# Eight-core hybrid trunk: padded rows of the weight scratch, and a new static order of mixer and MLP blocks

**Profile.** How to read it: one execution, slowest core, us unless ns; L and a number is a source line. 1 busy time by engine, 2 the same in 40 slices (tenths; PEclk the granted TensorE clock), 3 DMA queues, 4 the chain that set the end, 5 groups by cost and what they waited for, 6 DMA issues and landing times.

```text
span 2786.1 us, 53590 instructions; the slowest of 8 cores (2745.4 to 2786.1 us)
## 1 busy us (share of the span) xinstructions
PE 2514.8 (90%) x16249; PEld 1431.7 (51%) x16249; DVE 1515.4 (54%) x3176; ACT 1332.4 (48%) x3322; POOL 811.3 (29%) x1284
## 2 busy tenths in 40 slices
PE   3758999999999999998999999989898779999898
PEld 1435666655555455554555555545554445555454
DVE  0424555655655576655456564545465445567556
ACT  2535555555556433554454534454356555543312
POOL 2423222333333201433333312222344554420000
PEclk7879999999999999999789999999999899999999
DMA  9957456577567976699447662253225322245622
GB/s 163 150 108 173 170 146 184 164 175 185 145 133 146 227 229 205 149 204 168 133 121 180 176 236 79 99 179 136 93 96 177 121 84 76 59 121 164 200 99 95
DMA packets 178963, 414.14 MB, mean 149 GB/s; under 512 B 73136, under 2 KB 109152, under 8 KB 164448
## 3 DMA queue, kind: packets, MB, share of 16 engines
q1 hardware_dynamic: 159408, 334.44, 36.7%
q0 software_dynamic: 19280, 76.29, 19.8%
HBM read 405.04 MB, written 143.65 MB: 197 GB/s over the span
## 4 chain that ended last, share of the span: by engine, by line
PE 66%; DMA 10%; ACT 9%; issue 6%; DVE 5%; POOL 3%; SPq 0%; ACTq 0%; DVEq 0%; POOLq 0%
PE MB L1197 17%; PE MB L1205 17%; PE FB L977 14%; PE BB L1110 5%; DMA wu<-w_ub 2%; DMA x<-xacc 1%; DMA w_in_sb<-w_in 1%; PE FB L998 1%; DMA hp<-hst 1%; PE BB L982 1%; PE FB L1022 1%; POOL ft L1834 1%; PE FB L1024 1%; PE MB L1007 1%; ACT uT L1450 1%
## 5 line engine op out<-in xcount | busy, mean ns | idle before, releaser
L1197 PE MATMUL MB<-hTm,wu 128*128 128x384 bf16 (+4 forms) x4608 | 716.0, 301 | 49.8 <-DMA hTm<-hp 33.3
L1205 PE MATMUL MB<-wd,uT 128*128 128x512 bf16 (+1 forms) x2880 | 736.9, 386 | 21.6 <-DVE xacc L1689 10.5
L1689 DVE SCALAR_TENSOR_TENSOR xacc<-MB,r2t,xacc 128x512 f32<-128x512 f32 (+1 forms) x720 | 531.6, 745 | 155.8 <-PE MB L1205 144.7
L977 PE MATMUL FB<-w_in_sb,hT 128*128 128x512 bf16 (+1 forms) x2504 | 578.3, 376 | 41.7 <-DMA w_in_sb<-w_in 32.0
L1682 DVE TENSOR_TENSOR uT<-uT 128x384 bf16<-128x384 bf16 (+4 forms) x576 | 261.8, 456 | 602.4 <-ACT uT L1450 599.7
L1197 PEld LDWEIGHTS MB<-hTm,wu 128*128 128x128 bf16 x4608 | 426.1, 99 | 280.3 <-issue 75.4
L1450 ACT ACTIVATE uT<-MB 128x384 bf16<-128x384 f32 (+4 forms) x576 | 244.9, 427 | 521.8 <-PE MB L1197 519.9
L1205 PEld LDWEIGHTS MB<-wd,uT 128*128 128x128 bf16 (+1 forms) x2880 | 269.9, 100 | 292.7 <-issue 61.1
L977 PEld LDWEIGHTS FB<-w_in_sb,hT 128*128 128x128 bf16 x2504 | 246.4, 100 | 300.5 <-issue 91.4
L1230 ACT ACTIVATE ft<-FB,sstat 128x512 f32<-128x512 f32 x135 | 92.7, 687 | 247.0 <-PE FB L977 246.4
L1110 PE MATMUL BB<-w_o_sb,tq 128*128 128x512 bf16 x720 | 175.5, 389 | 6.2 <-ACT tq L1375 6.0
(11 more groups left out here) (210 smaller groups left out, 3457.1 us busy)
## 6 DMA issues: line engine op xcount, KB each, us to landing
wu<-w_ub SPq DMA_DIRECT2D x136, 512.0 KB, 4.7
wd<-w_db SPq DMA_DIRECT2D x68, 1024.0 KB, 5.8
X<-x SPq DMA_DIRECT2D x53, 512.0 KB, 5.0
xp<-X SPq DMA_DIRECT2D x45, 512.0 KB, 3.3
xacc<-xp SPq DMA_DIRECT2D x43, 512.0 KB, 5.7
w_ub<-w_up POOLq DMA_DIRECT2D x40, 512.0 KB, 11.4
w_db<-w_dn POOLq DMA_DIRECT2D x20, 1024.0 KB, 18.2
x<-xacc SPq DMA_DIRECT2D x32, 512.0 KB, 5.0
```

Source lines behind the costliest of these rows:

```text
L977: ins = e.matmul(FB[fb % 2][:, 0:c1 - c0], lhsT=hT[:, kc, :], rhs=w_in_sb[gi][:, kc, :], start=(kc == 0), stop=(kc == 7))
L1197: ins = e.matmul(MB[m % 3][:, 0:ntok], lhsT=wu[:, kc, f0:f0 + 128], rhs=hTm[:, kc, s['c0']:s['c0'] + ntok], start=(kc == 0), stop=(kc == 7))
L1205: ins = e.matmul(MB[m % 3][0:np_, :], lhsT=uT[s['ui']][:, fc, s['off']:s['off'] + np_], rhs=wd[:, fc, half * 512:(half + 1) * 512], start= ...
L1689: e.scalar_tensor_tensor(out=xh, in0=MB[m % 3][0:np_, :], scalar=r2t[0:np_, t['g']:t['g'] + 1], in1=xh, op0=ALU.mult, op1=ALU.add).then_in ...
```

**Old kernel.**

| what | value |
|---|---|
| time, median of 3 | 2811.49 us (2777.14 to 3087.37) |
| the profiled execution's own time | 2787.12 us |
| span of its slowest core (core 5) | 2786.1 us (cores: 2745.4 to 2786.1) |
| PE / DVE / ACT / POOL busy | 2514.8 / 1515.4 / 1332.4 / 811.3 us |
| chain that ended last | PE 66%, DMA 10%, ACT 9%, issue 6%, DVE 5%, POOL 3% |
| granted TensorE clock, mean per core | 0.952 to 0.968 |
| DMA | 414.14 MB, mean 149 GB/s |

**Reference program.**

```python
def mixer(h, k_prefix, v_prefix, s0, ...):
    proj = jnp.einsum('bld,de->ble', h, w_in_l)          # 1024 -> 2816
    q_a, k_a, v_a, q_h, f_h, i_h, g_h = jnp.split(proj, splits, axis=-1)
    ...
    att_out = window_attention(q_a, k_full, v_full, n_prefix_valid, sinks_l)
    ...
    o, S_fin = hgrn2_recurrence(q_in, k_in, v_in, log_f, s0)
    gate = jax.nn.silu(g_h.astype(jnp.float32)).reshape(B, L, HG_HEADS, HG_DV)
    hg_out = (rms_norm(o, out_norm_l) * gate).reshape(B, L, HG_VAL_WIDTH)
    mix = jnp.concatenate([att_out, hg_out], axis=-1)
    return mix, new_k, new_v, S_fin

def trunk(...):
    for l in range(DEPTH):
        h = rms_norm(x, attn_norm[l])
        mix, nk, nv, ns = mixer(h, ...)
        x = x + jnp.einsum('ble,ed->bld', mix, w_o[l])
        h = rms_norm(x, mlp_norm[l])
        u = jnp.square(jax.nn.relu(jnp.einsum('bld,df->blf', h, w_up[l])))   # 1024 -> 4096
        x = x + jnp.einsum('blf,fd->bld', u, w_down[l])                      # 4096 -> 1024
    return rms_norm(x, final_norm), ...
```

**Change tried.** The scratch of the bf16 weights gets rows of 2048 elements followed by 128 unused ones, where it was contiguous; a row is read and written as 4096 bytes out of 4352. The nine MLP groups go from 3, 3, 5, 6, 5, 6, 5, 6, 6 to 3, 4, 4, 5, 6, 6, 5, 6, 6 tiles. The rates at which MLP blocks are woven into mixer steps change (in part 3, up to its sixth tile, from 0.688 to 0.49; fronts 2.061 to 1.752), and so do a few entries of `PACE`. Two front steps instead of one follow `H2S`, the weight casts per pass move a little, the next tile's x is asked for later in the sample tile (`XEARLY`), and two delays (`LATE_IN` and `LATE_X`, 3 and 4 before) become 3 and 5. `KGAP` and `BLANK` hold the values that the code had.

```diff
--- before.py
+++ after.py
@@ -28,13 +28,17 @@
 UPLEAD = 1
 KT_AFTER = 'P5'
 LEAD = 3
-FRONTS = {'KE': 1, 'H2S': 1, 'OTA': 1, 'SC': 1, 'SU': 0, 'OO': 1, 'AT': 1, 'OTH': 1, 'QE': 0, 'PV': 0, 'OW': 1}
-PACE = {'P5': 1.4, 'P0': 1.09, 'NONE': 0.37, 'KP4': 0.71, 'SJ3': 0.85, 'SPV': 1.61, 'OO': 0.6, 'KLN': 1.74, 'KT': 1.15, 'SQK': 0.76, 'AT': 1.12, 'SJ1': 1.01, 'P3': 1.02, 'BG': 0.73, 'P1': 1.07, 'KM': 0.53, 'P2': 1.04, 'SEND': 1.39, 'KP3': 1.64, 'SA': 0.21, 'KSTATS': 0.43, 'H2S': 0.95, 'OTA': 1.17, 'KU': 0.87, 'CUM': 0.91}
-XEARLY = 5
+FRONTS = {'KE': 1, 'H2S': 2, 'OTA': 1, 'SC': 1, 'SU': 0, 'OO': 1, 'AT': 1, 'OTH': 1, 'QE': 0, 'PV': 0, 'OW': 1, 'H2B': 2}
+PACE = {'P5': 1.4, 'P0': 1.09, 'NONE': 0.37, 'KP4': 0.71, 'SJ3': 0.85, 'SPV': 1.61, 'OO': 0.6, 'KLN': 1.57, 'KT': 1.15, 'SQK': 0.76, 'AT': 1.12, 'SJ1': 1.01, 'P3': 1.02, 'BG': 0.73, 'P1': 1.07, 'KM': 0.53, 'P2': 1.04, 'SEND': 1.39, 'KP3': 1.64, 'SA': 0.12, 'KSTATS': 0.69, 'H2S': 0.95, 'OTA': 1.17, 'KU': 0.31, 'CUM': 0.91, 'KE': 1.0, 'SC': 0.9, 'H2': 0.9, 'CB': 0.42, 'H2B': 1.36, 'H2T': 0.64, 'XST': 1.96, 'KET': 2.26, 'HN': 0.96, 'STATS': 1.2, 'SF': 0.9, 'OTH': 1.0}
+XEARLY = 9
 SCALE_AT, BLEND_AT = 'P5', 'BG'
-GROUPS = (3, 3, 5, 6, 5, 6, 5, 6, 6)
-CAST_RATE = (0, 1, 2, 2, 2, 1, 3, 3, 0)
+GROUPS = (3, 4, 4, 5, 6, 6, 5, 6, 6)
+CAST_RATE = (0, 1, 2, 2, 2, 2, 4, 4, 0)
 PRE = 4
+RATE = {0: 0.585, 1: 0.638, 3: 0.49, 4: 0.462, 'K': 1.048, 'S': 1.893, 'SE': 1.769, 'A': 1.637, 'F': 1.752}
+KGAP = 5
+LATE_IN, LATE_X = 3, 5
+BLANK = {'KE': 1, 'OTA': 1, 'KLN': 1}
 CASTS = ([(w, 0, p) for p in range(PRE, NPASS) for w in ('up', 'dn')] + [('in', 1, i) for i in range(6)] + [('o', 1, i) for i in range(2)]
          + [(w, 1, p) for p in range(NPASS) for w in ('up', 'dn')]
          + [('in', 2, i) for i in (3, 4, 1, 0, 2, 5)] + [('o', 2, i) for i in range(2)]
@@ -233,7 +237,8 @@
         yield 1
         add('OTA', t)
         yield 1
-        yield 1
+        for _ in range(BLANK['OTA']):
+            yield 1
         t['w0'], t['w1'] = use('b2'), use('b0')
         for half in range(2):
             wo_fw[half] = t['k']
@@ -256,7 +261,8 @@
         yield 1
         add('KE', t)
         yield 1
-        yield 1
+        for _ in range(BLANK['KE']):
+            yield 1
         t['ba'], t['bu'], t['bo'] = use('b0'), use('b1'), use('b2')
         add('AT', t)
         yield 1
@@ -347,7 +353,8 @@
         yield
         add('KLN', t)
         yield
-        yield
+        for _ in range(BLANK['KLN']):
+            yield
         bp = 'b%d' % t['par']
         t['km'], t['kb'], t['ku'] = use(bp), use('b2'), use(bp)
         add('KM', t)
@@ -383,8 +390,6 @@
         if k > 0:
             add('LX', t, src=src, src2=stored.get(('x1', NM + t['i'])) if t['part'] == 3 else None)
 
-    rate_part = {0: 0.585, 1: 0.638, 3: 0.688, 4: 0.462}
-    rate_k, rate_s, rate_f = 1.009, 1.769, 2.061
     rate = [0.0]
 
     def mixer():
@@ -464,13 +469,13 @@
         k = 0
         while k < n:
             t = tiles[k]
-            rate[0] = rate_k if t['kind'] == 'K' else rate_s if t['smp'] else rate_part[4 if t['part'] == 3 and t['i'] > 5 else t['part']]
+            rate[0] = RATE['K' if t['kind'] == 'K' else ('S' if t['part'] == 0 else 'SE') if t['smp'] else 4 if t['part'] == 3 and t['i'] > 5 else t['part']]
             nx = tiles[k + 1] if k + 1 < n else None
             if t['kind'] == 'K':
                 ks = []
                 kk_ = k
                 while True:
-                    if kk_ < n and tiles[kk_]['kind'] == 'K' and (not ks or (len(ks) < 2 and ks[0][1] >= 5)):
+                    if kk_ < n and tiles[kk_]['kind'] == 'K' and (not ks or (len(ks) < 2 and ks[0][1] >= KGAP)):
                         while kk_ not in loaded:
                             want_x(kk_)
                             if kk_ not in loaded:
@@ -491,13 +496,13 @@
                             ks.remove(g_)
                 k = kk_
                 add('MERGE', tiles[k])
-                rate[0] = rate_f
+                rate[0] = RATE['F']
                 yield from Fg(k)
                 continue
             gb = B_sample(t) if t['smp'] else B(t)
             alone = t['smp'] or nx is None or nx['kind'] == 'K' or nx['l'] != t['l']
             if alone and not t['smp']:
-                rate[0] = rate_s
+                rate[0] = RATE['A']
             if k + 1 < n:
                 switch_w(k)
             in_sample[0] = t['smp'] and nx is not None
@@ -567,7 +572,7 @@
             add('FIN', t, gi=gi, slot=slot, d=acc_last[slot])
             slot_prev[slot] = ('y', gi)
             wait_fin.discard(slot)
-        later(3, fin)
+        later(LATE_IN, fin)
 
     def load_h(gi, slot):
 
@@ -588,7 +593,7 @@
         load_h(gi + 1, slot)
         done_pro.add((gi + 1, slot))
         wait_pro.add((gi + 1, slot))
-        later(4, lambda: load_x(gi + 1, slot))
+        later(LATE_X, lambda: load_x(gi + 1, slot))
 
     def load_u(half, prior):
         nq = state['q'] + 1
@@ -780,10 +785,19 @@
     ns_s = dout("ns_s", [2, NSMP, 4, 128, 128])
     x1 = dscr("x1", [(NA + 1) * 128, D])
     x2 = dscr("x2", [NM * 128, D])
-    w_ub = [[dscr("w_ub%d_%d" % (l, c), [128, 8, 256], BF16) for c in range(2 * NPASS)] for l in range(3)]
-    w_db = [[dscr("w_db%d_%d" % (l, p_), [128, 4, D], BF16) for p_ in range(NPASS)] for l in range(3)]
-    w_ib = [[dscr("w_ib%d_%d" % (l, gi), [128, 8, c1 - c0], BF16) for gi, (c0, c1) in enumerate(WGRP)] for l in range(1, 3)]
-    w_ob = [[dscr("w_ob%d_%d" % (l, hf), [128, 4, D], BF16) for hf in range(2)] for l in range(1, 3)]
+
+    def wscr(name, k, n):
+
+        rows = dscr(name, [128, k * n // 2048, 2048 + 128], BF16)
+        return rows[:, :, 0:2048]
+
+    w_ub = [[wscr("w_ub%d_%d" % (l, c), 8, 256) for c in range(2 * NPASS)] for l in range(3)]
+    w_db = [[wscr("w_db%d_%d" % (l, p_), 4, D) for p_ in range(NPASS)] for l in range(3)]
+    w_ib = [[wscr("w_ib%d_%d" % (l, gi), 8, c1 - c0) for gi, (c0, c1) in enumerate(WGRP)] for l in range(1, 3)]
+    w_ob = [[wscr("w_ob%d_%d" % (l, hf), 4, D) for hf in range(2)] for l in range(1, 3)]
+
+    def runs(ap):
+        return ap.rearrange("p k n -> p (k n)").rearrange("p (r c) -> p r c", c=2048)
     hp = dscr("hp", [(NA + 2 * NM + 2) * 128, D], BF16)
     xp = dscr("xp", [(NA + 2 * NM + 2) * 128, D])
 
@@ -1793,7 +1807,7 @@
                     else:
                         parts = [(w_ub[l][2 * i + h], w_up[l][2 * i + h]) for h in range(2)]
                     for dst, src in parts:
-                        e.dma_start(out=dst.rearrange("p k n -> p (k n)"), in_=src.rearrange("p k n -> p (k n)")).then_inc(w_cast[n % 4].h, w_cast[n % 4].up(n, 16))
+                        e.dma_start(out=dst, in_=runs(src)).then_inc(w_cast[n % 4].h, w_cast[n % 4].up(n, 16))
                 elif kd_ == 'P1':
                     p = before(t)
                     if p is not None:
@@ -2049,19 +2063,19 @@
                         n = CASTS.index(('in', s['l'], gi))
                         en.wait_ge(fb_full, s['prior'][gi])
                         en.wait_ge(w_cast[n % 4], n)
-                        e.dma_start(out=w_in_sb[gi][:], in_=w_ib[s['l'] - 1][gi]).then_inc(win_hw[gi].h, win_hw[gi].up(s['l'], 16))
+                        e.dma_start(out=runs(w_in_sb[gi][:]), in_=w_ib[s['l'] - 1][gi]).then_inc(win_hw[gi].h, win_hw[gi].up(s['l'], 16))
                 elif kd_ == 'WO':
                     en.wait_ge(bb_full, (0, s['prior']['w1']))
                     for hf in range(2):
                         n = CASTS.index(('o', s['l'], hf))
                         en.wait_ge(w_cast[n % 4], n)
-                        e.dma_start(out=w_o_sb[:, hf * 4:hf * 4 + 4, :], in_=w_ob[s['l'] - 1][hf]).then_inc(wo_hw[hf].h, wo_hw[hf].up(s['l'], 16))
+                        e.dma_start(out=runs(w_o_sb[:, hf * 4:hf * 4 + 4, :]), in_=w_ob[s['l'] - 1][hf]).then_inc(wo_hw[hf].h, wo_hw[hf].up(s['l'], 16))
                 elif kd_ == 'WU':
                     q, l, p_, c = s['q'], s['l'], s['p'], s['c']
                     r = c % 3
                     if c < 2 * PRE + 3:
                         en.wait_ge(wu_ld[r], c - 3)
-                        e.dma_start(out=w_ub[0][c - 3], in_=wu_ring[r][:]).then_inc(wu_st[r].h, wu_st[r].up(c - 3, 16))
+                        e.dma_start(out=w_ub[0][c - 3], in_=runs(wu_ring[r][:])).then_inc(wu_st[r].h, wu_st[r].up(c - 3, 16))
                     if q >= PRE:
                         en.wait_ge(mb_full, s['prior'])
                         if c < 2 * PRE + 3:
@@ -2072,13 +2086,13 @@
                         else:
                             n = CASTS.index(('up', l, p_))
                             en.wait_ge(w_cast[n % 4], n)
-                        e.dma_start(out=wu_ring[r][:], in_=w_ub[l][cl_]).then_inc(wu_hw[r].h, wu_hw[r].up(c, 16))
+                        e.dma_start(out=runs(wu_ring[r][:]), in_=w_ub[l][cl_]).then_inc(wu_hw[r].h, wu_hw[r].up(c, 16))
                 elif kd_ == 'WD':
```

(4 more changed lines are left out.)

**Estimate beforehand.** The prediction took TensorE to bound the kernel, busy 90% of the span. Gains of 20 to 30 us (idle filled), 5 (padding) and 3 (groups) made about 30 us off some 2785 us: 2755 us, range 2715 to 2800.

**After the run.** Change in run time: -0.62%.

The kernel after takes 2764.83 us (median of 7; 2750.34 to 2960.21), the kernel before, measured beside it, 2779.01 us. In some executions the cores of one die or of both run at a lower granted clock and the time is some per cent longer, so every ratio here compares executions without that, and of a trace that has it only the other cores are read. The ratio is 0.9938, 95% interval 0.9917 to 0.9959: 17 us less (2779.01 x 0.0062), interval 11 to 23 us. The profiled execution has a span of 2758.5 us on its slowest core (core 6); cores 2716.7 to 2758.5 us.

What follows compares the result with a forecast made beforehand.

Steps and rivals of the forecast that it cites:

- TensorE bounds the kernel, and only its idle time can be won: Whole span: TensorE busy 90%, idle about 271 of 2787 us, so no reordering can be worth more than that.
- Between 1900 and 2400 us new pacing and one more front step fill 20 to 30 of 61 us: Part with the lower MLP rate: a third to a half of TensorE's 61 us idle filled, 20 to 30 us.
- The start hardly changes: First 300 us: idle time from loads of input weights (32.0 us) and first hidden tiles (21.4 us) is hardly touched.
- The padding gives at most 9 us, likely 5: Weight reads of 512 and 1024 KB: only one wait, 8.8 us for an up-projection slice, so at most 9, likely 5.
- Groups of 4 save 3 us, since 256 narrow matmuls go: MLP up matmuls: one chunk of 128 columns goes over eight passes, 256 matmuls, saving 3 us.
- The strongest way to the other side was a lower rate that starves TensorE: Between 1900 and 2200 us idle grows about 30 us, deferred blocks lengthen the tail: 2815 us; slower by over 2% 0.07.

**Why the prediction was right in direction and range, and which steps of it failed.**

The forecast was a gain of about 30 us, to 2755 us, with 2715 to 2800 us as the range; measured were 17 us less, 2764.83 us. **The main cause is the new static order, which takes idle time of TensorE away in three places and makes some in a fourth; perhaps half of the gain needs the padded rows as well.** In the mean of four cores (0, 1, 3 and 7) TensorE's busy time is the same before and after (2484.9 and 2485.4 us), and its idle time falls from 269.2 to 253.4 us, as much as the spans (15.3 us). With the new order and contiguous rows the kernel took 0.9966 of the time before (0.9944 to 0.9988), with the padded rows on the old order 1.0003 (0.9983 to 1.0022), with both 0.9938 (0.9917 to 0.9959). The first and the last interval overlap, so what the rows add to the order is likely and not settled.

Stretches are named here by the mixer tiles at whose store `xp<-X` they begin and end, counted without the K tiles: 0 to 20 are part 0, 21 the first sample tile, 22 to 32 part 1, 33 to 43 part 3, 44 the last sample tile. Idle times are means of the four cores unless others are named.

- *TensorE bounds the kernel, and only its idle time can be won.* Right, as above. MLP and mixer work is the same in both; the order decides how much of the waiting it covers. (The 271 us of idle time in the forecast's sum are 272.2, which changes nothing.)
- *Between 1900 and 2400 us new pacing and one more front step fill 20 to 30 of 61 us.* Right place, size too large. From tile 33 to 40, about that stretch, idle time falls from 45.3 to 36.1 us, and in the K tiles, most of which lie ahead of it, from 30.8 to 26.7 us: 13 us together, of which the 4 us of the K tiles may be chance. The cause is read from the program's own order: MLP blocks ahead of tiles 34 to 38 went from 23, 9, 4, 0, 0 to 17, 16, 16, 4, 0. Before, the supply of blocks ran dry at tile 35, and the mixer's chain (exponent, copy of the mix, transposes) was left bare; now it lasts three tiles. With the old rate put back in the whole change the kernel is 1.0% slower than with it, and idle time from tile 33 to 36 is 26.7 us instead of 10.4; 4.6 to 8.3 us of that is a wait for hidden tiles.
- *The start hardly changes.* Wrong: up to tile 4 it lost 9.3 us of idle time (105.3 to 96.0). The long load waits are nearly the same there. The step that failed counted the one more front step between 1900 and 2400 us alone, but it follows `H2S`, ScalarE's statistics of the new hidden state, a step of all tiles but the K tiles. With the old pacing table put back in the whole change, the order up to tile 6 is that of the kernel before but for this front step, and the idle time up to tile 4 is 96.8 us; with the padded rows alone on the old order it is 108.2 us. TensorE's waits there for GpSimd's `qab` go from 4.2 us to none with the front step, those for VectorE's `KC` from 11.6 to 8.7 us.
- *The padding gives at most 9 us, likely 5.* On the old order it gave nothing that can be measured. The step that failed counted only the waits of the kernel before. The new order, by its groups and casts, issues 2.5 MB of weight reloads and 1.5 MB of other loads within 5 us, just ahead of three casts of GpSimd's queue, and TensorE waits for an up slice at about 708 us, where it had not waited. With contiguous rows that wait is 17.5 to 19.0 us on cores 0, 1 and 3, with padded rows 5.4 to 12.9 us there and 5.7 to 18.7 us on the other cores. Idle time from tile 12 to 20 on cores 0, 1 and 3 is 7.0 us before, 38.0 us with contiguous rows, 24.7 us with padded ones. So the padding mends a part of a wait that the order makes.
- *Groups of 4 save 3 us, since 256 narrow matmuls go.* No such saving is seen. The up matmuls of the kernel after on core 0, by form:

```profile
L1211 PE MATMUL MB<-hTm,wu 128*128 128x384 bf16 x2048 | 374.3, 328 | 6.7 <-DMA wu<-w_ub 3.4 <-DVE xacc L1703 2.5 <-DMA hTm<-hp 0.8
L1211 PE MATMUL MB<-hTm,wu 128*128 128x256 bf16 x1792 | 239.2, 279 | 26.1 <-DMA hTm<-hp 16.4 <-DMA wu<-w_ub 5.4 <-DMA wu<-w_up 2.8
...
L1211 PE MATMUL MB<-hTm,wu 128*128 128x320 bf16 x512 | 81.7, 307 | 7.1 <-DMA hTm<-hp 7.1
...
L1211 PE MATMUL MB<-hTm,wu 128*128 128x128 bf16 x256 | 20.0, 225 | 4.4 <-DMA hTm<-hp 3.5 <-DVE xacc L1703 0.9
```

  They sum to 715.2 us; before it was 709.3 us (709.9 and 713.5 us in the mean of the four cores). The chunks of 128 columns halve, but 512 matmuls of 384 columns also became narrower ones, and these cost more per column (239.2 us / 1792 / 256 = 0.52 ns; 374.3 / 2048 / 384 = 0.48 ns). What the groups are worth lies elsewhere: with the old groups and casts in the new order the kernel is 1.5% slower than with the new ones, by waits spread over the span, whose cause no run shows.
- *The strongest way to the other side was a lower rate that starves TensorE.* The sign came true for that rate alone on the old order (1.0049), but by another way. Idle time from tile 33 to 36 grew by 10 us (21.3 to 31.5, cores 1 and 3 to 7). TensorE did not lack MLP blocks (42 ahead of tiles 34 to 38, 36 before): it came to the load of the next group's hidden tiles 4 steps behind its issue, which stood in SyncE's queue behind the last stores of the group before, and waited 7.1 to 11.6 us. With 20 steps put between load and use that wait is gone, and the stretch is 6.6 us shorter; the time of that kernel (1.0016, 0.997 to 1.0061) doesn't settle how much of the loss this was.

**The parts do not add up.** In the whole change, the new rate of part 3 is worth 1.0% (1.0042 without it), the groups and casts 1.5% (1.0085 without them), the new pacing of single steps 1.5% (1.0084 without it); the whole is worth 0.6%. Each of these three kernels is slower than the kernel before. The rate alone costs 0.5%, the rate with the groups 1.5%. So no one of these parts carries the gain; what was measured is the net of waits removed (11.3 us of idle time from tile 33 to 36, 8.3 us from 21 to 28, in which a wait of 6.3 us in the mean for a weight slice was, 9.3 us up to tile 4) and of waits made (17.7 us from tile 12 to 20, of which 10.2 us are for the slice at 708 us and 9.4 us for VectorE's part of the mix). What the forecast had too much, 13 us, was given back there. That the time came within the range owes something to luck: about 13 us were won where 20 to 30 had been forecast, 17.6 us in two places that the forecast did not name, and 17.7 us were lost in a third.

What stays open: which of the entries of the pacing table matter, why the old groups meet more short waits in the new pacing, how much of the gain needs the padded rows, and whether the casts or the crowded reloads make the wait at 708 us. By the one trace of the new order on contiguous rows its idle time over the span is no less than before (268.3 and 267.1 us, cores 0, 1 and 3), so that kernel's 0.3% is not explained by idle time.

**What to carry to other kernels.**

Where engines run a fixed order, moving a little work changes what every later step meets, so the parts of a retuned order must be judged together: here each of three parts, undone alone, cost 1.0 to 1.5%, and the whole change gained 0.6%. Before timing, read the built order itself: how many filler blocks stand beside each step, where they run dry, and how many steps lie between a load and its first use. A data layout that does nothing in one order (1.0003) may matter in another that makes its transfers meet: idle time in the stretch where they meet was 38.0 us without it and 24.7 us with it.

**What the runs showed of the hardware that was not expected.**

Weight reloads issued close together, just ahead of three casts, took several times as long to land: 29.0 us in the median for three up slices with contiguous rows, against 5.0 us for the two slices of the kernel before in the same stretch of the same core. The Trainium skill says in "DMA: Bandwidth & Descriptors", section "Queues, rings and completion order", that each DMA engine takes turns between the queues that have work for it, a whole packet at a time. The trace agrees in so far as SyncE's and GpSimd's transfers of that moment were in flight together and both landed late; it does not show the turns, nor what the casts alone cost. The 16 DMA engines were busy for the whole of the wait (share 1.00 in the first row below). That rows of 4352 bytes instead of 4096 shorten the landing then was measured in one trace of each kernel (the slowest down weights between 640 and 740 us take 28.1 to 30.1 us with contiguous rows on cores 0 to 3, 12.9 to 18.4 us with padded ones, up to 23.7 us on cores 4 to 7), but no run here shows why.

The granted clock fell in that wait, but the wait cost little more than its length. In the 100 us around the 11.0 us wait the granted clock is 0.91, around the 18.3 us wait 0.86, and 1.00 in the same stretch of the kernel before, which has no such wait. Core 3 of the kernel with the new order and contiguous rows:

```profile
640.00:740.00 100.00, 76.33 (x514) 47.62 (x513) 43.54 (x88) 39.68 (x98) 24.52 (x46) 0.86 0.74 176
```

Most of the lower clock falls in the wait itself. Core 3 of the kernel after, the 11.0 us wait, the 3 us behind it and what follows:

```profile
696.70:707.70 11.00, 0.03 (x1) 0.06 (x2) 0.35 (x1) 0.64 (x3) 2.59 (x3) 0.67 1.00 171
707.70:710.70 3.00, 3.00 (x12) 1.67 (x13) 0.29 (x1) 1.06 (x2) 0.00 (x0) 0.50 1.10 152
710.70:740.00 29.30, 28.87 (x206) 17.77 (x205) 16.18 (x34) 15.94 (x44) 7.90 (x20) 1.00 0.72 162
```

TensorE stood idle when the clock fell, and the clock was back at 1.00 (2.4 GHz) 3 us after it had begun to work again, at 0.50 (1.2 GHz) until then. The 16 matmuls behind the wait (1.87 and 2.58 us for eight each) take 1.5 us more than the same ones 5 us later:

```profile
707.67 1.87 PE L1211 MATMUL MB<-hTm,wu 128*128 128x256 bf16 x8 [11.00 <-DMA wu<-w_ub]
709.33 2.58 PE L1124 MATMUL BB<-w_o_sb,tq 128*128 128x512 bf16 x8
...
713.04 1.04 PE L1211 MATMUL MB<-hTm,wu 128*128 128x256 bf16 x8
713.92 1.89 PE L1124 MATMUL BB<-w_o_sb,tq 128*128 128x512 bf16 x8
```
